# Dilated attention: the head-wise sums of squares of keys and queries as two products of rounded operands

## The chip, the cores and the metric

The kernel runs on one core of one Trainium2 chip. Its time is the device time of one execution in microseconds (us), and the lower it is the better. The engines are named as the profile names them: PE (matrix products) with PEld (its loads of stationary operands), DVE (vector), ACT (scalar functions), POOL (GpSimd) and SP (which issues the DMAs here).

## What is computed

The reference chains two blocks of two layers each over 512 tokens of 1024 channels. The change lies in the second layer's mixer, a dilated attention of 16 heads of 64 channels in three groups (window and dilation 128/1, 512/4, 2048/16). What matters of it is the norm of the queries and keys, head by head:

```python
def rms_norm(x, g):
    xf = x.astype(jnp.float32)
    y = xf * lax.rsqrt(jnp.mean(xf * xf, axis=-1, keepdims=True) + EPS)
    return (y * g.astype(jnp.float32)).astype(x.dtype)
...
    proj = (h @ w_in).reshape(B, S, N_DIL_GROUPS, 3, DIL_HEADS, DIL_HEAD_DIM)
    for gi, (window, dilation) in enumerate(DIL_GROUPS):
        q = rms_norm(proj[:, :, gi, 0], g_q[gi])
        k = rms_norm(proj[:, :, gi, 1], g_k[gi])
        v = proj[:, :, gi, 2]
        o, lse = dilated_group(q, k, v, pos, table, window, dilation)
```

## The kernel before

The stage is `dilated`. Five programs, one for each engine, run against one another through counting semaphores; each engine works strictly in the order in which its program is written. Nothing is scheduled by a planner.

Channels lie on the 128 partitions and the 512 tokens along the row, so one tile of 128x512 holds the queries (or keys) of two heads. There are 24 such pairs, p = 8g + j: eight pairs j in each of three groups g. Every weight comes as a unit of 128x512 through four slots: SP loads it (`w_raw`), ACT rounds it (`w_hi`, L2151), POOL subtracts to get the rest (`w_lo`, L1885), and PE multiplies three times with rounded operands of the type fp32r (hi by hi, lo by hi, hi by lo: L1958 to L1960 for queries and keys, L1988 to L1990 for values).

For each pair and for each of keys (k) and queries (q) the norm goes over five engines' steps:

- `project` on PE (two units, x = 0 and 1, twelve products each) fills PSUM bank 1 (k) or 0 (q);
- `raw` on DVE (L2296) copies the bank to `ks` or `qs`;
- `square` on ACT (L2170) writes the squares to `sq`, one buffer for both kinds, so a square waits until the other kind's sum is done (`ss_k`, `ss_q`);
- `square_sums` on PE (L1998) multiplies `sq` with `blk`, the constant 128x128 matrix `blk64` that adds up each head's 64 channels, in float32, into the same bank;
- `root` on ACT (L2179, L2181) makes the inverse root, and `scale` on DVE (L2304) applies it.

Work runs two pairs ahead. The iteration for pair p does, on PE: `score(p)`, the sum of the queries of pair p + 1, `project("k", p + 2)` in two halves, with the transposes `turn` of head 0's probabilities (L2025) between them and head 1's behind them, units of values if the pair has any (pairs 4, 5, 12, 13 and 20 on have none), `project("q", p + 2)`, and between its halves the sum of the keys of pair p + 2 and the weighted values (`outputs`, L2043). Group 0 has 256 keys to a block and does scores, turns and outputs twice in an iteration. On DVE `centre` (L2317, L2321) adds the bias to the scores and takes the maximum; on ACT `exps` (L2190) makes the probabilities, and `turn` on PE waits for them. In groups 1 and 2 `join` (L2355, L2360 or L2363) merges a pair's output with the groups before, and in group 2 `sums` (L2343, L2345, L2350) makes a reciprocal that `inverses` on ACT (L2210) spreads; `inverses` stands ahead of the keys' `root` in ACT's order. Where a new group begins, `rows_hi` (ACT, L2158) and `rows_lo` (DVE, L2288) make the group's reordered tokens, rows 0 to 3 at the end of pairs 5 and 13, rows 4 to 7 at the start of pairs 6 and 14. `hand_over` and `hand_back` carry the statistics of a group into the next one's order at pairs 5, 9, 13 and 17.

## Time and profile before

| | |
|---|---|
| median of three runs | 3398.91 us (3396.22 to 3399.67) |
| the profiled execution | 3395.23 us |
| its span, from first to last instruction | 3393.1 us |
| PE busy | 3199.9 us, 94% |
| DVE, ACT, POOL busy | 1940.1, 1262.1, 1278.8 us |
| the dilated stage in the trace | about 835 to 1450 us |
| granted PE clock, mean | 0.979 |

The page gives shares of the whole span. A change in one stage is read from that stage: from a view of its stretch, and from the order of time around the instructions that change. A row of the order of time has a start, a duration, the engine, the line, what is written from what, a count where rows are merged, and in brackets the idle time of the engine just before with what ended it. A float32 product shows as two records. Ends of PE's rows are modelled and overlap; what a product takes of PE is the time to the next start.

### The profile page before, as it was taken

To read this page: it belongs to the slowest core of one execution; us is meant where nothing else is said; L and a number is where in the kernel's file an instruction comes from. 1 tells how busy PE (TensorE), PEld (TensorE's weight loads), DVE (VectorE), ACT (ScalarE), POOL (GpSimd) and SP (SyncE) were. 2 spreads that over 40 slices of the span, in tenths; PEclk is the share of its full clock that TensorE was granted. 3 is DMA by queue.
4 is the path that set the end of the run, shared out by engine and by line. 5 is a ranking of instruction groups with operands and counts; after the bars stand their busy time and mean duration, and the time that the engine had idled before them with its cause. 6 is when DMAs were issued, how large, how long until landed. Compare 5 with 4: busy or idle time off the path is not lost.

```text
span 3393.1 us, 60215 instructions
## 1 busy us (share of the span) xinstructions
PE 3199.9 (94%) x24180; PEld 2445.2 (72%) x24180; DVE 1940.1 (57%) x2455; ACT 1262.1 (37%) x2222; POOL 1278.8 (38%) x729
## 2 busy tenths in 40 slices
PE   6899899999999989999999998888899999999998
PEld 4455578887777767778887876666678787478876
DVE  7357566555455464656556685555467455753345
ACT  3345432224455465532224434333322224232222
POOL 0034334444655544334444432000245443134443
PEclk9999999999999999999999999899999999999999
DMA  6334135443433433235443221000155343023322
GB/s 261 105 94 120 56 131 198 144 170 116 136 118 111 119 86 106 76 126 197 145 170 115 78 72 46 10 14 20 59 190 180 128 157 103 19 87 93 98 93 81
DMA packets 280625, 375.40 MB, mean 111 GB/s; under 512 B 59830, under 2 KB 208858, under 8 KB 269146
## 3 DMA queue, kind: packets, MB, share of 16 engines
q1 hardware_dynamic: 276056, 358.39, 33.3%
q10 hardware_dynamic: 4354, 13.98, 1.1%
q8 instruction: 155, 2.54, 0.3%
q14 instruction: 60, 0.49, 0.0%
HBM read 356.57 MB, written 15.73 MB: 110 GB/s over the span
## 4 chain that ended last, share of the span: by engine, by line
PE 71%; issue 9%; DVE 9%; POOL 3%; DVEq 3%; ACT 2%; ACTq 0%; DMA 0%; SPq 0%; POOLq 0%
PE ps L542 13%; PE ps L546 13%; PE ps L543 13%; POOL w_lo L530 3%; PE ps L1958 2%; PE ps L1959 2%; PE ps L1960 2%; PE ps L1229 2%; PE ps L1145 1%; PE ps L1988 1%; PE ps L1989 1%; PE ps L1990 1%; PE ps L1998 1%; PE ps L2959 1%; PE ps L2961 1%
## 5 line engine op out<-in xcount | busy, mean ns | idle before, releaser
L530 POOL TENSOR_TENSOR w_lo<-w_raw,w_hi 128x1024 fp32r<-128x1024 f32 x288 | 713.7, 2479 | 1022.2 <-ACT w_hi L521 1022.2
L542 PE MATMUL ps<-h_hi,w_hi 128*128 128x512 f32 x2304 | 906.8, 394 | 37.4 <-ACT h_hi L753 13.4
L543 PE MATMUL ps<-h_hi,w_lo 128*128 128x512 f32 x2304 | 903.5, 392 | 0.0
L546 PE MATMUL ps<-h_lo,w_hi 128*128 128x512 f32 x2304 | 825.8, 392 | 0.0
L521 ACT ACTIVATE w_hi<-w_raw 128x1024 fp32r<-128x1024 f32 x288 | 305.5, 1061 | 1091.7 <-PE ps L546 1061.7
L542 PEld LDWEIGHTS ps<-h_hi,w_hi 128*128 128x128 f32 x2304 | 436.7, 190 | 138.0 <-issue 29.5
L543 PEld LDWEIGHTS ps<-h_hi,w_lo 128*128 128x128 f32 x2304 | 437.0, 190 | 90.7
L546 PEld LDWEIGHTS ps<-h_lo,w_hi 128*128 128x128 f32 x2304 | 436.2, 189 | 91.8
L1885 POOL TENSOR_TENSOR w_lo<-w_raw,w_hi 128x512 fp32r<-128x512 f32 x208 | 270.6, 1314 | 316.8 <-ACT w_hi L2151 315.2
L915 DVE TENSOR_TENSOR h_lo<-big,h_hi 128x512 fp32r<-128x512 f32 x100 | 243.0, 2430 | 230.1 <-ACT h_hi L521 230.0
L705 DVE SCALAR_TENSOR_TENSOR big<-yT,cond,big 128x2048 f32<-128x2048 f32 x63 | 173.6, 2756 | 89.3 <-DMA yT<-in_ada_w 89.0
L2151 ACT ACTIVATE w_hi<-w_raw 128x512 fp32r<-128x512 f32 x204 | 126.3, 627 | 181.2 <-PE ps L1960 99.8
L1958 PE MATMUL ps<-h_hi,w_hi 128*128 128x512 f32 x368 | 158.6, 431 | 6.0 <-DVE dil_h_lo L2288 5.4
L2910 POOL TENSOR_TENSOR w_lo<-w_raw,w_hi 128x512 fp32r<-128x512 f32 x70 | 95.0, 1361 | 156.1 <-ACT w_hi L2833 155.9
L1960 PE MATMUL ps<-dil_h_lo,w_hi 128*128 128x512 f32 x368 | 145.9, 396 | 0.0
L1959 PE MATMUL ps<-h_hi,w_lo 128*128 128x512 f32 x368 | 145.9, 396 | 0.0
L2561 DVE TENSOR_SCALAR tmp<-ps,cols 128x512 f32<-128x512 f32 x44 | 35.6, 809 | 140.5 <-PE ps L546 135.0
L2190 ACT ACTIVATE tmp<-big 128x128 f32<-128x128 f32 (+1 forms) x192 | 82.0, 428 | 80.3 <-DVE big L2324 40.3
L3475 POOL TENSOR_TENSOR w_lo<-w_raw,w_hi 128x512 fp32r<-128x512 f32 x16 | 20.2, 1275 | 228.3 <-ACT w_hi L3846 228.3
L2959 PE MATMUL ps<-h_hi,w_hi 128*128 128x512 f32 x248 | 99.8, 402 | 4.3 <-DVE big L3285 2.2
L2961 PE MATMUL ps<-h_lo,w_hi 128*128 128x512 f32 x248 | 97.4, 393 | 0.0
L2960 PE MATMUL ps<-h_hi,w_lo 128*128 128x512 f32 x248 | 97.3, 392 | 0.0
(540 smaller groups left out, 5298.8 us busy)
## 6 DMA issues: line engine op xcount, KB each, us to landing
w_raw<-in_mlp_w SPq DMA_DIRECT2D x128, 512.0 KB, 3.6
yT<-in_ada_w SPq DMA_DIRECT2D x56, 1024.0 KB, 5.9
w_raw<-in_dil_w_in SPq DMA_DIRECT2D x192, 256.0 KB, 3.0
w_raw<-in_ffn_w_up SPq DMA_DIRECT2D x176, 256.0 KB, 3.0
w_raw<-in_ffn_w_down SPq DMA_DIRECT2D x44, 512.0 KB, 3.5
h_free<-in_ada_w SPq DMA_DIRECT2D x20, 1024.0 KB, 5.0
w_raw<-in_ab_w_in SPq DMA_DIRECT2D x70, 256.0 KB, 2.9
yT<-in_ada_w SPq DMA_DIRECT2D x32, 512.0 KB, 6.5
```

The source lines that it names most:

```text
L521: return self.nc.scalar.activation(dst, src, ACT.Copy)
L530: self.nc.gpsimd.tensor_tensor(self.w_lo[:, s, :], self.w_raw[:, s, :], self.w_hi[:, s, :].bitcast(F32), ALU.subtract).then_inc(sg["w_spli ...
L542: self.nc.tensor.matmul(out, w_hi, h_hi, start=start, stop=False)
L543: self.nc.tensor.matmul(out, w_lo, h_hi, start=False, stop=False)
L546: return self.nc.tensor.matmul(out, self.w_hi[:, s, lo:lo + P], self.h_lo[:, h, :], start=False, stop=stop)
L705: last = self.nc.vector.scalar_tensor_tensor(dst, src, self.cond[:, b, k:k + 1], dst, ALU.mult, ALU.add)
L915: nc.vector.tensor_tensor(self.h_lo[:, j, :], rhs(n), self.h_hi[:, j, :].bitcast(F32), ALU.subtract)\
L1885: nc.gpsimd.tensor_tensor(quarter(self.w_lo, n), quarter(self.w_raw, n), quarter(self.w_hi, n).bitcast(F32), ALU.subtract).then_inc(sg["w_ ...
L1958: nc.tensor.matmul(self.ps[:, bank, :], w_hi, self.h_hi[:, k, :], start=k == 0, stop=False)
L1959: nc.tensor.matmul(self.ps[:, bank, :], w_lo, self.h_hi[:, k, :], start=False, stop=False)
L1960: last = nc.tensor.matmul(self.ps[:, bank, :], w_hi, h_lo[:, k, :], start=False, stop=k == KT - 1)
L2959: nc.tensor.matmul(self.ps[:, i % 2, :], w_hi, self.h_hi[:, k, :], start=k == 0, stop=False)
```

## The change

ACT computes every square twice: as before into `sq` in float32, and again from the same source into `sq_hi`, of the rounded type fp32r (in a free sixth of `tmp`). The signal `sq_k` or `sq_q` comes with the second. DVE subtracts in a new step `square_rest`, `sq` less `sq_hi`, into `sq_lo`, which lies in the place of `sq`. PE multiplies `sq_hi` with `blk_r`, a rounded copy of `blk64` (exact, made once by ACT), and adds the product of `sq_lo` with `blk_r`, for which it waits on a new semaphore `sq_rest_k` or `sq_rest_q`. Nothing else is moved.

```diff
+        sq_hi = nc.alloc_sbuf_tensor_at("sq_hi", [P, SEQ], F32R, offset=self.at_tmp + 4 * 5 * SEQ)[:]
+        sq_lo = nc.alloc_sbuf_tensor_at("sq_lo", [P, SEQ], F32R, offset=self.at_big + 4 * 20480)[:]
+        blk_r = self.blk_r[:]
...
                 pe.wait_ge(sg[f"sq_{kind}"], sg.at(f"sq_{kind}", 8 * g + j + 1))
-                nc.tensor.matmul(self.ps[:, "qk".index(kind), :], blk, sq, start=True, stop=True).then_inc(sg[f"ss_{kind}"], 1)
+                nc.tensor.matmul(self.ps[:, "qk".index(kind), :], blk_r, sq_hi, start=True, stop=False)
+                pe.wait_ge(sg[f"sq_rest_{kind}"], sg.at(f"sq_rest_{kind}", 8 * g + j + 1))
+                nc.tensor.matmul(self.ps[:, "qk".index(kind), :], blk_r, sq_lo, start=False, stop=True).then_inc(sg[f"ss_{kind}"], 1)
...
-                nc.scalar.activation(sq, qs if kind == "q" else ks, ACT.Square).then_inc(sg[f"sq_{kind}"], 1)
+                nc.scalar.activation(sq, qs if kind == "q" else ks, ACT.Square)
+                nc.scalar.activation(sq_hi, qs if kind == "q" else ks, ACT.Square).then_inc(sg[f"sq_{kind}"], 1)
...
             round_to(6)
+            nc.scalar.activation(blk_r, self.c["blk64"][:], ACT.Copy)
             square("k", 0)
...
+            def square_rest(kind, p):
+                if p >= 24:
+                    return
+                v.wait_ge(sg[f"sq_{kind}"], sg.at(f"sq_{kind}", p + 1))
+                nc.vector.tensor_tensor(sq_lo, sq, sq_hi.bitcast(F32), ALU.subtract).then_inc(sg[f"sq_rest_{kind}"], 1)
...
             raw("k", 0)
             raw("q", 0)
+            square_rest("k", 0)
+            square_rest("q", 0)
...
             raw("k", 1)
+            square_rest("k", 1)
             scale("k", 1)
             raw("q", 1)
+            square_rest("q", 1)
...
                 raw("k", p + 2)
                 turned(g, j, 0, 1)
+                square_rest("k", p + 2)
...
                 if j == 5 and g < 2:
                     rows_lo(g + 1, range(4))
+                square_rest("q", p + 2)
                 evict(vb)
```

DVE, from the end of pair 5 to the start of pair 6, before: the raw query of pair 7 (`big<-ps`), the turn's copy, four rows of the next group (`dil_h_lo`), then the centring of pair 6.

```order
L2296 COPY big<-ps 128x512
L2398 COPY tmp<-ps 128x512
L2288 SCALAR_TENSOR_TENSOR dil_h_lo<-yT,mod,h_hi 128x512 x4
L2317 TENSOR_TENSOR big<-ps,big 128x512
L2321 TENSOR_REDUCE big<-big 128x2
```

The same place on DVE after the change:

```order
L2306 COPY big<-ps 128x512
L2414 COPY tmp<-ps 128x512
L2298 SCALAR_TENSOR_TENSOR dil_h_lo<-yT,mod,h_hi 128x512 x4
L2312 TENSOR_TENSOR sq_lo<-big,sq_hi 128x512
L2333 TENSOR_TENSOR big<-ps,big 128x512
L2337 TENSOR_REDUCE big<-big 128x2
```

The subtraction for the query of pair 7 stands behind the four rows and ahead of the centring.

DVE in group 2, second half of an iteration, before: the raw key, the turn's copy, the three small steps of `sums`, then the key's scaling.

```order
L2296 COPY big<-ps 128x512
L2398 COPY tmp<-ps 128x512
L2343 TENSOR_TENSOR big<-big 128x4x2
L2345 TENSOR_TENSOR big<-big 128x4x2
L2350 RECIPROCAL big<-big 128x8
L2304 SCALAR_TENSOR_TENSOR big<-big,small,tmp 128x512
```

The same place on DVE after the change:

```order
L2306 COPY big<-ps 128x512
L2414 COPY tmp<-ps 128x512
L2312 TENSOR_TENSOR sq_lo<-big,sq_hi 128x512
L2359 TENSOR_TENSOR big<-big 128x4x2
L2361 TENSOR_TENSOR big<-big 128x4x2
L2366 RECIPROCAL big<-big 128x8
L2320 SCALAR_TENSOR_TENSOR big<-big,small,tmp 128x512
```

The key's subtraction stands ahead of `sums`, so ahead of the reciprocal that `inverses` on ACT waits for.

PE in pair 4 (group 0), before: the last transposes of the first scores' probabilities, the second scores, the keys' sum and the weighted values.

```order
L2025 MATMUL ps<-c_ident,tmp 128x128 x4
L2010 MATMUL ps<-big 128x256 x4
L1998 MATMUL ps<-big,c_blk 128x512
L2043 MATMUL ps<-tmp,big 64x128 x8
L1958 MATMUL ps<-h_hi,w_hi 128x512
```

The same place on PE after the change:

```order
L2033 MATMUL ps<-c_ident,tmp 128x128 x4
L2018 MATMUL ps<-big 128x256 x4
L2004 MATMUL ps<-sq_hi,blk_r 128x512
L2006 MATMUL ps<-sq_lo,blk_r 128x512
L2051 MATMUL ps<-tmp,big 64x128 x8
L1964 MATMUL ps<-h_hi,w_hi 128x512
```

One product has become two, in the same place; the second has a wait of its own.

## Rows read from the trace of the kernel before

**Rows 1.** The page's first part: busy time, share of the span, instructions.

```profile
PE 3199.9 (94%) x24180; PEld 2445.2 (72%) x24180; DVE 1940.1 (57%) x2455; ACT 1262.1 (37%) x2222; POOL 1278.8 (38%) x729
```

**Rows 2.** Windows view of the stage: stretch, length, busy time, clock, DMA.

```profile
835.00:1450.00 615.00, 589.03 (x3195) 444.60 (x3195) 325.04 (x488) 329.61 (x774) 316.87 (x245) 0.99 0.37 106
```

**Rows 3.** Groups by line and shape: busy us, mean ns, idle before.

```profile
L1998 PE MATMUL ps<-big,c_blk 128*128 128x512 f32 x96 | 52.5, 628 | 3.6 <-ACT big L2170 3.6
```

**Rows 4.** The transposes' line L2025: idle before it, us and times, until.

```profile
  ACT tmp L2190: 24.3, 23
```

**Rows 5.** Order of time, PE: the float32 product and its neighbours.

```profile
942.14 1.13 PE L1998 MATMUL ps<-big,c_blk 128*128 128x512 f32 x2
943.20 1.09 PE L2043 MATMUL ps<-tmp,big 128*64 128x128 f32 x16
...
1106.38 1.02 PE L1998 MATMUL ps<-big,c_blk 128*128 128x512 f32 x2
1107.33 1.09 PE L2043 MATMUL ps<-tmp,big 128*64 128x128 f32 x16
1108.36 0.50 PE L1958 MATMUL ps<-h_hi,w_hi 128*128 128x512 f32 x1
1108.69 0.39 PE L1959 MATMUL ps<-h_hi,w_lo 128*128 128x512 f32 x1
1108.92 0.39 PE L1960 MATMUL ps<-dil_h_lo,w_hi 128*128 128x512 f32 x1
```

**Rows 6.** Order of time, ACT and PE: squares, and one sum behind its square.

```profile
835.87 0.63 ACT L2170 ACTIVATE big<-big 128x512 f32<-128x512 f32 x1 [3.61 <-DVE big L2296]
...
938.72 0.63 ACT L2170 ACTIVATE big<-big 128x512 f32<-128x512 f32 x1
...
991.08 0.63 ACT L2170 ACTIVATE big<-big 128x512 f32<-128x512 f32 x1
991.76 1.12 PE L1998 MATMUL ps<-big,c_blk 128*128 128x512 f32 x2
```

**Rows 7.** Order of time, ACT: the last square and what follows it.

```profile
1415.36 0.63 ACT L2170 ACTIVATE big<-big 128x512 f32<-128x512 f32 x1
1415.89 1.13 ACT L2216 ACTIVATE h_hi<-hT 128x512 fp32r<-128x512 f32 x2
```

**Rows 8.** Single lines (min/median/max ns), then two groups of the page.

```profile
L2374 DVE TENSOR_TENSOR h_lo<-hT,h_hi x8: 670/688/694, 1416.5 to 1448.9; 128x512 fp32r<-128x512 f32 x8
...
L2345 DVE TENSOR_TENSOR big<-big x16: 168/1110/1174, 1102.2 to 1442.1; 128x8 f32<-128x8 f32 x16
...
L1885 POOL TENSOR_TENSOR w_lo<-w_raw,w_hi 128x512 fp32r<-128x512 f32 x208 | 270.6, 1314 | 316.8 <-ACT w_hi L2151 315.2
...
L915 DVE TENSOR_TENSOR h_lo<-big,h_hi 128x512 fp32r<-128x512 f32 x100 | 243.0, 2430 | 230.1 <-ACT h_hi L521 230.0
```

**Rows 9.** Order of time, pair 11: sum, centring, last exponential, transposes.

```profile
1162.82 1.13 PE L1998 MATMUL ps<-big,c_blk 128*128 128x512 f32 x2
1162.94 0.69 DVE L2317 TENSOR_TENSOR big<-ps,big 128x512 f32<-128x512 f32 x1 [2.99 <-PE ps L2010]
1166.36 0.18 ACT L2190 ACTIVATION_READ_ACCUMULATOR tmp<-big 128x1 f32 x1
1166.60 0.66 PE L2025 MATMUL ps<-c_ident,tmp 128*128 128x128 f32 x4
```

**Rows 10.** Start of pair 6: rows on DVE, and a window behind them.

```profile
1023.58 5.67 DVE L2288 SCALAR_TENSOR_TENSOR dil_h_lo<-yT,mod,h_hi 128x512 fp32r<-128x512 f32 x4 [1.22 <-ACT h_hi L2158]
...
1027.00:1033.00 6.00, 5.78 (x25) 4.36 (x25) 4.93 (x8) 2.34 (x6) 0.00 (x0) 0.50 0.02 4
```

**Rows 11.** Order of time, pair 20: reciprocal on DVE, its user and the root.

```profile
1392.40 0.20 DVE L2350 RECIPROCAL big<-big 128x8 f32<-128x8 f32 x1
1392.63 0.63 ACT L2210 ACTIVATE big<-big 128x512 f32<-128x512 f32 x1 [1.53 <-DVE big L2350]
...
1393.69 0.67 ACT L2179 ACTIVATE tmp<-ps,eps 128x512 f32<-128x512 f32 x1
```

7 lines of the change are left out of this document (5 added, 2 removed).

## The prediction

> **What bounds the kernel now.** I read the page's busy times first, then the stretch from 835 to 1450 us, which holds the dilated stage, then the line of the product that is replaced, and last the order of time around it. The span is 3393.1 us, PE is busy for 94% of it [rows 1], and in the stage for 589 of 615 us at a granted clock of 0.99 [rows 2]. So PE sets the pace, and a microsecond taken from PE counts wherever nothing else ends a wait right behind it. The reader should see two things more. The product of the squares with `blk` is a float32 one, and every one of the 48 shows as two records, 96 in all, 52.5 us busy [rows 3]. And DVE and ACT, busy for about half of the stage [rows 2], end PE's waits at one place of each pair: the transposes of the first head's probabilities (`turn`, L2025), where an engine queue of PE stood 23 times for ACT's exponentials, 24.3 us in all, some of it counted for both queues [rows 4]. Pairs and their sums are numbered from 0 to 23, as in the code.
>
> **What a product costs, before and after.** The float32 product holds PE from its start to the next instruction: 943.20 - 942.14 = 1.06 us, or 1107.33 - 1106.38 = 0.95 us [rows 5]. A product of two rounded operands of the same 128x512 shape follows its neighbour by 1108.92 - 1108.69 = 0.23 us, and the first one after other weights by 1108.69 - 1108.36 = 0.33 us [rows 5]. Two of them cost 0.46 to 0.56 us. The saving lies between 0.95 - 0.56 = 0.39 and 1.06 - 0.46 = 0.60 us; I take 0.50, the middle, since both switches occur. If every one of the 48 counted, that were 24 us.
>
> **What the sum now waits for.** Before: DVE copies the raw product out (0.69 us), ACT squares it (0.63 us), and PE may start 0.68 us after the square's start (991.08 to 991.76) [rows 6]. After: ACT squares twice. Its next instruction starts 0.53 us behind a square (1415.36 to 1415.89) [rows 7], so the rounded square ends at 0.53 + 0.63 = 1.16 us. Then DVE subtracts; the same shape, two SBUF operands to a rounded one, takes 0.688 us in this stage [rows 8]. With 0.05 us between engines each way (991.08 + 0.63 to 991.76), the second product can start 1.16 + 0.05 + 0.69 + 0.05 = 1.95 us behind the square's start instead of 0.68. PE does the first product meanwhile. A sum whose PE turn comes 1.7 us or more behind the square therefore loses nothing. In 38 of the 48 it does: 938.72 to 942.14, 3.42 us [rows 5, 6], is typical. In ten it comes at 0.68 to 0.70 us, as at 991.08 to 991.76 (the first, this and the last square have rows, [rows 6, 7]): the opening's first key (square at 835.87) and second query (880.29), the keys and queries of pairs 6 and 7 (991.08, 1000.84, 1012.04, 1021.80), and the queries of pairs 14, 15, 22 and 23 (1203.72, 1222.31, 1398.28, 1415.36). There no value units lie between on PE. Such a sum ends at 1.95 + 0.23 = 2.18 us where it ended at 0.68 + 1.0: a loss of 0.5 us instead of a gain.
>
> **Where the saving is taken back.** In the groups with dilation 4 and 16 the centring of the scores on DVE starts when the scores are done (L2317 at 1162.94, behind the scores that end at 1162.82). ACT's exponentials end 3.6 us later, at 1166.54, and PE arrives at its transposes at 1166.60 [rows 9]. A cheaper sum of the queries lies between the scores and these transposes, so PE only arrives 0.5 us earlier and waits. This holds for the queries of pairs 9 to 13 and 16 to 21, eleven sums, and for pair 5's, where copies of the values come ahead of the centring: twelve sums with no gain. Credits of queries: pairs 0, 2, 3, 4 and 8, 5 x 0.5. The keys' sum lies in the second half of a pair, with only PE work behind it, and counts: 17 x 0.5 (pairs 1 to 5, 8 to 13, 16 to 21). The keys of pairs 14, 15, 22 and 23 I put with the losses below. Together 22 x 0.5 = **11.0 us gained** (8.6 to 13.2).
>
> **Losses.** (1) Five of the ten exposed sums (keys 0, 6 and 7, queries 1 and 6), 0.5 each, 2.5 us. The subtraction can also meet a GpSimd instruction: the 128x8 additions at L2345 take 0.168 us at least and 1.110 us in the middle [rows 8], so a wait of up to one GpSimd instruction, 1.314 us in the mean [rows 8]. I take 0.3 on average, 1.5 us more: 4.0 (2.5 to 9.0).
> (2) Pair 7's query. The code puts its subtraction behind the four `rows_lo` of DVE, which run 5.67 us from 1023.58 [rows 10]. PE took the first projection of the next group row by row between them; now it stands before the second product of the sum until all four rows and the subtraction are done, about 1030.1, and then does twelve projections, at the granted clock of 0.50, the lower level of 1.2 GHz, that the stretch behind its gaps already had [rows 10]. But the next transposes wait for DVE anyway, so I take 2.0 (1 to 4). (3) Pair 15's query, the same place one group on: 1.4 (0.5 to 2.5). (4) Pair 14's query: DVE centres the next scores 1.3 us later and a hand-over of the statistics waits for that, less its key's 0.5: 1.0 (0.5 to 2).
> (5) Pairs 22 and 23. DVE does the keys' subtraction ahead of the running sums, whose reciprocal (1392.40) releases `inverses` on ACT (1392.63, after 1.53 us of waiting); ACT's root of the keys (1393.69) is queued behind that [rows 11]. The rounded square delays this by 0.53 us and the subtraction by some 0.6, so the root, the scaling, the join and the raw query come 1.1 us later, and the query's own subtraction holds the centring by 0.9 more: 2.0 and 1.8 us, 3.8 (2.4 to 5).
> (6) ACT's rounding of weights behind each square comes 0.53 us later and the subtraction can push back the copies of values before a centring: 1.1 (0 to 3). The other subtractions and second squares cost nothing, since DVE and ACT idle for 290 and 285 us of the stage [rows 2]; without that cover they would cost 48 x 0.69 and 48 x 0.53 us. The copy of `blk64` runs once while ACT waits: nothing.
> Sum: 4.0 + 2.0 + 1.4 + 1.0 + 3.8 + 1.1 = **13.3 us lost**. Net: +2.3 us. The profiled execution took 3395.2 us; the runs' median is 3398.9 us, so I forecast 3398.9 + 2.3 = 3401 us.
>
> **Rivals.** *GpSimd and DVE collide* (slower): of the operations on DVE only those with two SBUF operands stretch; the same subtraction takes 2.43 us in other stages, beside longer GpSimd instructions [rows 8]. If each exposed subtraction waits 1.3 us instead of 0.3 (5 x 1.0), and two of those ahead of the copies of values (2 x 1.2) too, the sum becomes 2.3 + 7.4, 3408.6 us; with more than 4.5 us of such waits it is measurably slower. For it: GpSimd is busy for half of the stage [rows 2]. Against it: the subtraction is released straight by ACT, ahead of the next weights that ACT rounds for GpSimd. The Trainium skill (SBUF — State Buffer, "Who interferes with whom") says that a VectorE instruction with two SBUF inputs and a GpSimd instruction that reads SBUF block one another fully, whichever is first; by that rule the trace's 0.168 and 1.110 us are one instruction alone and behind another, and both appear.
> *PE's time counts more than I allow* (faster): if the exponentials move up with PE, because their pairs are reached earlier by another chain, and the losses stay at their lower ends (6.9 us), the twelve swallowed sums give 6 us more: 11 + 6 - 6.9 = 10.1 us gained, 3389 us. Against it: 1166.54 and 1166.60 [rows 9].
> *All is hidden or the second product is slow*: a product of rounded operands at the float32 price would add up to 48 us; the rows at 0.23 us [rows 5] rule it out, so it has no share.
>
> **How the numbers follow.** Forecast 0.62, collision 0.25, faster 0.13. About 0.2%, 6.8 us, can be told from no change here: below 3392.1 or above 3405.7 us. So faster 0.13, same 0.62, slower 0.25. The ends of the terms do not all meet: all good is 6.9 - 13.2, all bad 25.5 - 8.6. The range reaches 6 us down and 11 us up, to 3393 and 3410 us, taking in the collision but not the faster rival.
>
> **What would show it.** The two products at about 0.5 us together and the stage's PE busy time down by some 20 us, while PE's waits for DVE and ACT grow by as much: at the second product ten times, at the transposes of the first head, and for some 7 us where the rows of the second group are made. I am wrong if the transposes' waits don't grow with the saving, if the ten sums show no wait for DVE, or if PE waits for weights (`w_lo`) in the stage, which it hardly does now.

## The result, and the profile after

The changed kernel took 3411.02 us (median of 7 runs, 3406.05 to 3416.12), the kernel before 3399.59 us beside it: a ratio of 1.0032, 95% interval 1.002 to 1.0044. That is 11.4 us slower, where 2.3 us had been forecast, and just outside the range, which ended at 3410 us. A repeat (e5 below) gave 1.0038 (1.0026 to 1.005), 11.3 us.

The page of the changed kernel, busy time (answers to [rows 1]):

```profile
PE 3199.4 (94%) x24180; PEld 2456.5 (72%) x24180; DVE 1985.8 (58%) x2503; ACT 1287.0 (38%) x2271; POOL 1285.8 (38%) x729
```

Its stage in the windows view (answers to [rows 2]; the figure ahead of the DMA share is the granted clock):

```profile
835.00:1450.00 615.00, 570.76 (x3130) 443.66 (x3128) 363.85 (x524) 347.28 (x805) 322.81 (x242) 0.96 0.37 105
```

PE is busy 18 us less in the same 615 us, as forecast, and the stage is slower all the same: its clock fell from 0.99 to 0.96. The groups by line in the stage (busy us, mean ns, idle before), for the two products that answer to [rows 3], and the subtraction:

```profile
L2004 PE MATMUL ps<-sq_hi,blk_r 128*128 128x512 f32 x48 | 23.6, 491 | 9.7 <-ACT sq_hi L2179 9.7
L2006 PE MATMUL ps<-sq_lo,blk_r 128*128 128x512 f32 x48 | 20.8, 432 | 13.8 <-DVE sq_lo L2312 13.8
...
L2312 DVE TENSOR_TENSOR sq_lo<-big,sq_hi 128x512 fp32r<-128x512 f32 x48 | 42.3, 882 | 33.1 <-ACT sq_hi L2179 33.1
```

What ended the idle time (us, times; both of PE's queues counted) at the second product's line L2006, and at the transposes' line L2033, which answers to [rows 4]:

```profile
  DVE sq_lo L2312: 31.3, 23
...
  ACT tmp L2199: 30.0, 26
```

By the groups, PE waits 9.7 + 13.8 = 23.5 us at the sums, where it was 3.6 [rows 3], and the transposes wait longer. What the page does not say is what comes behind such a wait. The order of time on DVE and PE in the opening, from the first copy of a raw product to the second sum:

```profile
836.53 1.29 DVE L2306 COPY big<-ps 128x512 f32<-128x512 f32 x2 [3.14 <-PE ps L651]
...
838.46 0.50 PE L2004 MATMUL ps<-sq_hi,blk_r 128*128 128x512 f32 x1 [1.96 <-ACT sq_hi L2179]
839.18 0.50 PE L2006 MATMUL ps<-sq_lo,blk_r 128*128 128x512 f32 x1 [0.22 <-DVE sq_lo L2312]
...
840.31 0.63 PE L1996 MATMUL ps<-w_lo,h_hi 128*128 128x512 f32 x1
840.74 0.63 PE L1994 MATMUL ps<-w_hi,h_hi 128*128 128x512 f32 x1
...
846.71 0.48 PE L2004 MATMUL ps<-sq_hi,blk_r 128*128 128x512 f32 x1
847.02 0.39 PE L2006 MATMUL ps<-sq_lo,blk_r 128*128 128x512 f32 x1
847.25 0.39 PE L1994 MATMUL ps<-w_hi,h_hi 128*128 128x512 f32 x1
```

The window over the rows in the middle:

```profile
840.00:846.00 6.00, 6.00 (x20) 4.94 (x18) 1.11 (x1) 2.14 (x4) 1.53 (x2) 0.50 0.31 87
```

Behind the wait the products of the values follow one another every 0.43 us; from 847 us on it is 0.23 again. The window gives the granted clock as 0.50, the level of 1.2 GHz. In the kernel before, PE waits 1.44 us at this place (order of time, DVE and PE):

```profile
835.15 1.29 DVE L2296 COPY big<-ps 128x512 f32<-128x512 f32 x2 [3.14 <-PE ps L648]
...
836.55 1.12 PE L1998 MATMUL ps<-big,c_blk 128*128 128x512 f32 x2 [1.44 <-ACT big L2170]
```

and the same window has 1.00:

```profile
840.00:846.00 6.00, 6.00 (x33) 4.78 (x32) 0.00 (x0) 2.89 (x6) 1.31 (x2) 1.00 0.23 73
```

The stage has two stretches of such 0.43 us steps before, and nine after, two of them in the opening; by the granted clock of the trace 13.7 us of the stage are at 1.2 GHz before, and 44.4 us after. The second kind of place is a wait that was there before and has become longer, as at the transposes of pairs 10 and 12. Order of time on PE, before:

```profile
1144.38 0.66 PE L2025 MATMUL ps<-c_ident,tmp 128*128 128x128 f32 x4 [1.15 <-ACT tmp L2190]
...
1190.14 0.66 PE L2025 MATMUL ps<-c_ident,tmp 128*128 128x128 f32 x4 [1.14 <-ACT tmp L2190]
```

The window around the second of them, before:

```profile
1190.00:1204.00 14.00, 12.99 (x82) 9.98 (x82) 8.40 (x13) 7.97 (x20) 7.50 (x6) 1.00 0.27 78
```

Order of time on PE at the same transposes, after, with two of the projections that follow:

```profile
1151.51 0.66 PE L2033 MATMUL ps<-c_ident,tmp 128*128 128x128 f32 x4 [2.02 <-ACT tmp L2199]
...
1197.34 0.66 PE L2033 MATMUL ps<-c_ident,tmp 128*128 128x128 f32 x4 [2.00 <-ACT tmp L2199]
...
1198.56 0.63 PE L1966 MATMUL ps<-dil_h_lo,w_hi 128*128 128x512 f32 x1
1198.99 0.63 PE L1964 MATMUL ps<-h_hi,w_hi 128*128 128x512 f32 x1
```

The same window, after, and one behind the transposes of pair 10:

```profile
1151.00:1156.00 5.00, 4.49 (x24) 3.82 (x25) 2.27 (x6) 4.84 (x16) 0.53 (x1) 1.00 0.18 49
...
1190.00:1204.00 14.00, 12.00 (x61) 9.34 (x60) 9.31 (x14) 8.46 (x26) 7.78 (x7) 0.88 0.31 85
```

Both waits grew from 1.15 or 1.14 us to 2.0. Behind pair 12's the clock fell, and behind pair 10's it held.

The Trainium skill (TensorE: Matmul & The Clock Gate, "HAM oscillation — how this bites in real kernels") tells of a kernel whose waits put TensorE back to the slow clock, so that each piece of work behind a wait starts slowly. The rows of the opening agree, with 0.43 us a step against 0.23, and those of pair 10 show that it doesn't happen behind every wait of this kind; that page's example waits for DMA, here it is ACT and DVE.

**How the kernels are compared.** Two numbers stand for each run: the median against the kernel before on the same chip, and the stage alone in the profile, from the first copy of a raw product on DVE to the first score product of pair 23 on PE. Before that is 1429.93 - 835.15 = 594.8 us, after 1444.38 - 836.53 = 607.9 us, 13.1 us more. The second number is needed because unchanged stages differ from one execution to the next: the time from the last score to the end of the span lay between 1956 and 1977 us. One of these stretches, with the same instructions in every kernel, in the windows view of e1 below:

```profile
2100.00:2700.00 600.00, 541.57 (x10704) 416.62 (x10704) 343.92 (x561) 190.06 (x304) 154.84 (x70) 0.96 0.24 81
```

and of e18:

```profile
2100.00:2700.00 600.00, 543.44 (x10796) 417.84 (x10797) 335.74 (x557) 187.49 (x304) 149.69 (x68) 0.93 0.24 79
```

So the time of a single execution says little about some microseconds, and each one's own mean clock says more: over 339 executions, taken kernel by kernel, the time falls by 2.0 us for each 0.001 of mean granted clock (a straight line through the differences from each kernel's own mean; correlation -0.83).

### The profile page after: what moved, and what is told of

The parts are those of the page before. It is cut to its first block, busy times and chain, and to the rows that moved or that the text cites. A ratio compares the mean times of both kernels' runs of the same rounds, so it can differ in the third digit from the quotient of the medians.

```text
span 3411.0 us, 60312 instructions
## 1 busy us (share of the span) xinstructions
PE 3199.4 (94%) x24180; PEld 2456.5 (72%) x24180; DVE 1985.8 (58%) x2503; ACT 1287.0 (38%) x2271; POOL 1285.8 (38%) x729
## 4 chain that ended last, share of the span: by engine, by line
PE 69%; issue 9%; DVE 9%; POOL 3%; ACT 3%; DVEq 3%; ACTq 0%; DMA 0%; POOLq 0%; SPq 0%
PE ps L545 13%; PE ps L546 13%; PE ps L549 13%; PE ps L1964 2%; PE ps L1966 2%; PE ps L1965 2%; POOL w_lo L533 2%; PE ps L1148 1%; PE ps L1994 1%; PE ps L1996 1%; PE ps L1995 1%; PE ps L2981 1%; PE ps L1232 1%; PE ps L2982 1%; PE ps L2983 1%
## 5 line engine op out<-in xcount | busy, mean ns | idle before, releaser
L545 PE MATMUL ps<-h_hi,w_hi 128*128 128x512 f32 x2304 | 905.3, 393 | 36.6 <-ACT h_hi L756 13.1
```

What stands on the lines that cost most here:

```text
L545: self.nc.tensor.matmul(out, w_hi, h_hi, start=start, stop=False)
```

## The experiments

All have 9 to 12 executions, beside 23 to 35 of the kernel before. "Stage" is the stage of the profile, less the 594.8 us of before; "to pair 0" and "to pair 8" are the same difference up to the first scores of these pairs; the clock is the mean over the executions, with that of the kernel before beside it. The changed kernel's repeat stands first.

| run | median less before, us | ratio, interval | to pair 0 | to pair 8 | stage | clock, before |
|---|---|---|---|---|---|---|
| e5 the changed kernel | +11.3 | 1.0038 (1.0026 to 1.0050) | +3.9 | +4.6 | +13.6 | .9728, .9781 |
| e1 first sum late | +0.6 | 1.0006 (.9993 to 1.0019) | -1.1 | -2.1 | +2.9 | .9766, .9783 |
| e13 the same again | +1.0 | 1.0006 (.9991 to 1.0020) | -0.9 | -1.5 | +7.5 | .9757, .9771 |
| e2 kept busy | +5.0 | 1.0013 (1.0002 to 1.0025) | -0.2 | -1.4 | +5.1 | .9788, .9783 |
| e10 only opening busy | +10.6 | 1.0034 (1.0021 to 1.0047) | +0.4 | +1.1 | +10.1 | .9741, .9772 |
| e7 before, square twice | +11.3 | 1.0032 (1.0016 to 1.0047) | +4.7 | +8.3 | +12.5 | .9763, .9781 |
| e3 no rest | -1.0 | .9995 (.9982 to 1.0008) | +3.4 | +1.7 | +0.4 | .9754, .9783 |
| e4 one product | -13.6 | .9959 (.9948 to .9970) | -1.2 | -8.2 | -15.2 | .9761, .9783 |
| e15 rest of keys alone | +0.3 | 1.0009 (.9995 to 1.0023) | +3.2 | +2.5 | +7.2 | .9747, .9771 |
| e8 rest first | +8.4 | 1.0026 (1.0011 to 1.0040) | +3.9 | +3.9 | +12.1 | .9745, .9781 |
| e14 queries 10 to 13 late | +8.5 | 1.0032 (1.0017 to 1.0046) | +3.9 | +4.5 | +13.3 | .9738, .9771 |
| e6 all moved | +4.0 | 1.0009 (.9998 to 1.0021) | -1.4 | -5.8 | +0.1 | .9751, .9781 |
| e9 sums covered | +1.0 | .9999 (.9987 to 1.0012) | -0.3 | -6.7 | +0.5 | .9741, .9772 |
| e16 three moves | +4.9 | 1.0017 (1.0005 to 1.0029) | -1.1 | -2.4 | +6.0 | .9758, .9771 |
| e11 shifted, 7 products | +18.8 | 1.0047 (1.0030 to 1.0065) | +5.5 | +4.6 | +13.4 | .9719, .9772 |
| e12 shifted, 14 products | +17.0 | 1.0049 (1.0034 to 1.0065) | +7.9 | +5.6 | +14.4 | .9718, .9772 |
| e17 covered keys | -2.6 | .9989 (.9973 to 1.0005) | +0.6 | -1.9 | -3.4 | .9775, .9774 |
| e18 covered keys and queries | +7.6 | 1.0020 (1.0004 to 1.0036) | +0.8 | -2.5 | +1.6 | .9747, .9774 |

The theory formed after the first comparison: most of the loss is not the waits at the sums but the time at 1.2 GHz behind longer waits (the clock theory). The rival: the waits and the extra work themselves (the latency theory).

### Is it the clock? The changed kernel again, and a kernel kept busy

**e5**, no edit.

> The changed kernel once more, beside the kernel before on one chip, so that each execution's time can be set against its own granted clock. Clock theory (the longer waits at the sums lower TensorE's granted clock, and most of the loss is time at 1.2 GHz): 8 to 13 us over the kernel before, its executions at a median clock near 0.973 against 0.978 to 0.979, the slower of them those with the lower clock; at equal clock it lies within 4 us of the kernel before. Behind equal waits the clock will not fall at the same places as in the first profile. Latency theory (the waits themselves and the extra work on ScalarE and VectorE are the loss): 8 to 13 us over before as well, but at equal clock still 8 or more.

Its executions have a clock of 0.9728 in the mean, the kernel before's 0.9781. At 2.0 us for each 0.001 that is 10.6 of the 11.2 us between the two means; at equal clock, by that line, 0.6 us are left. The clock theory's expectation holds but for its last sentence: the stretches at 1.2 GHz stood behind the same waits as in the first profile.

**e2** fills the waits with repeated products whose result nobody reads.

```diff
+                if kind == "q" and p in (14, 15):
+                    pe.wait_ge(sg["v_out"], sg.at("v_out", 8))
+                    keep_busy(3, 6)
                 pe.wait_ge(sg[f"sq_{kind}"], sg.at(f"sq_{kind}", 8 * g + j + 1))
+                for _ in range({7: 26, 15: 22}.get(p, 0) if kind == "q" else 0):
+                    nc.tensor.matmul(self.ps[:, "qk".index(kind), :], blk_r, sq_hi, start=True, stop=True)
                 nc.tensor.matmul(self.ps[:, "qk".index(kind), :], blk_r, sq_hi, start=True, stop=False)
...
-                pe.wait_ge(sg["probs"], sg.at("probs", n + 1))
...
+                if hh == 0 and u == 0 and 8 * g + j in (4, 10, 12, 15):
+                    keep_busy(6, 7)
+                pe.wait_ge(sg["probs"], sg.at("probs", n + 1))
...
+            keep_busy(4, 8)
             square_sums("k", 0)
```

> The changed kernel with every wait left where it is, but PE repeats products of rounded operands whose result nobody reads ahead of waits that were followed by half clock: at the opening (8), at the sums of queries 14 and 15 (6 each), between the two products of the sums of queries 7 and 15 (26 and 22) and ahead of the transposes of pairs 4, 10, 12 and 15 (7 each). Clock theory: the nine stretches at half clock, 28.6 us together, shrink to under 12 us, and the time falls 6 to 9 us under the changed kernel, to 2 to 6 us over the kernel before. Latency theory: no gain, since no wait is shorter; 11 to 13 us over the kernel before, or more for the repeats.

The repeats for queries 7 and 15 stand ahead of the first of the two products, behind the wait for its square, and not between the two.

The stage in its windows view:

```profile
835.00:1450.00 615.00, 586.95 (x3271) 455.88 (x3270) 372.60 (x533) 351.86 (x819) 325.00 (x244) 1.00 0.37 106
```

At a clock of 1.00 the stage is 8.0 to 8.5 us shorter than the changed kernel's, though it does more products and waits for the same work of ACT and DVE. The latency theory, which expected no change, falls. The median agrees: 5.0 us over the kernel before, where the changed kernel's repeat is 11.3 over it. The 5.1 us of the stage that stay hold the waits themselves and what the repeated products overhang, so by these profiles the low clock costs 8 us of the 13 or more.

### The opening

**e1** and **e13** (the same kernel twice) move one sum.

```diff
-            square_sums("k", 0)
             for x, m in enumerate((16, 19, 22, 37, 40, 43)):
...
                 values(rows_of(0, x, 1))
+                if x == 0:
+                    square_sums("k", 0)
```

> The changed kernel, but in the opening PE does the first unit of values ahead of the first keys' sum instead of behind it, so that the square and the subtraction are done when PE comes. Clock theory (what the prediction left out: a longer wait of PE is followed by a stretch at the lower level of the granted clock): the 1.96 and 0.22 us of waiting at the opening go away, and so do the 5.5 us at half clock behind them; 4 to 5 us under the changed kernel, so 6 to 7 us over the kernel before. Latency theory (PE only loses what it waits): 1 to 1.5 us under the changed kernel, some 10 us over the one before.

> The changed kernel with only the opening's first sum moved behind the first unit of values, once more. Its first profile ran through the waits of 1.97, 1.47, 2.02 and 2.52 us at full clock, while the kernel with the opening kept busy fell to 1.2 GHz at the same waits; is that a property of the kernel or of that one execution? A property: within 4 us of the kernel before again, and in the profile at most one of these four waits has a stretch at 1.2 GHz behind it. Chance: 5 to 9 us over the kernel before, and two or more of the four have one.

**e10** leaves the sum where it is and puts eight repeated products ahead of it.

```diff
+            keep_busy(4, 8)
             square_sums("k", 0)
...
```

> The changed kernel with eight repeated rounded products (1.8 us, into a bank that nobody reads) ahead of the opening's first sum, over the wait of 1.96 us; nothing else. Clock theory: the opening does not fall to 1.2 GHz, the first score is reached 3 to 6 us earlier than in the changed kernel, and the whole is 4 to 6 us under it if only the opening changes, or 8 to 12 us under it if, as in the kernel with the first sum late, the later stretches behind waits of 1.5 to 2.5 us go as well. Latency theory: no change, or slower by what the eight products overhang.

All three reach pair 0 without the stretch at 1.2 GHz, 3.0 to 5.0 us earlier than the changed kernel and its repeat. In e1 the clock then also held behind waits of 1.97, 1.47, 2.02 and 2.52 us; in e13 it fell behind three of these four. The same place in both in the order of time on PE, e1 first:

```profile
1118.70 0.42 PE L2074 MATMUL ps<-c_ident,big 16*128 16x16 f32 x4 [1.47 <-DVE big L2404]
...
1120.69 0.39 PE L1964 MATMUL ps<-h_hi,w_hi 128*128 128x512 f32 x1
1120.92 0.39 PE L1965 MATMUL ps<-h_hi,w_lo 128*128 128x512 f32 x1
```

and e13:

```profile
1119.03 0.42 PE L2074 MATMUL ps<-c_ident,big 16*128 16x16 f32 x4 [1.47 <-DVE big L2404]
...
1121.59 0.63 PE L1966 MATMUL ps<-dil_h_lo,w_hi 128*128 128x512 f32 x1
1122.02 0.63 PE L1964 MATMUL ps<-h_hi,w_hi 128*128 128x512 f32 x1
```

One wait, one program, two clocks: between the two executions the stage differs by 7.5 - 2.9 = 4.6 us. Of my two readings of e1 the repeat decides for chance as to the profile, but its median again lay within 1 us of the kernel before, which belongs to the other. Both of e1's own forecasts missed: the clock theory said 6 to 7 us over the kernel before, the latency theory some 10, and it came out 0.6 over. e10 missed the clock theory's total as well, 0.8 us under the changed kernel's repeat where 4 to 6 or 8 to 12 were expected; its profile has no stretch at 1.2 GHz in the opening and all the later ones of the changed kernel, and its stage is 3.0 us shorter than the changed kernel's. Why moving the sum helps the median by more than 10 us and filling the wait by 1 is not shown.

**e7** is the kernel before, float32 product and all, with each square computed twice.

```diff
+                nc.scalar.activation(self.tmp[:, 5, :], qs if kind == "q" else ks, ACT.Square)
                 nc.scalar.activation(sq, qs if kind == "q" else ks, ACT.Square).then_inc(sg[f"sq_{kind}"], 1)
```

> The kernel before with its float32 product, but every square computed twice (the first one thrown away), so that each sum is released about 0.54 us later and nothing else is changed. Latency theory: ten exposed sums by 0.54 us, 4 to 6 us over the kernel before at an unchanged clock. Clock theory: 7 to 14 us over before, median clock 0.001 to 0.004 lower, and the opening at 1.2 GHz behind a wait of about 2.0 us at the first sum in place of 1.44.

Its opening in the order of time on PE:

```profile
838.17 1.12 PE L1998 MATMUL ps<-big,c_blk 128*128 128x512 f32 x2 [1.96 <-ACT big L2171]
...
840.15 0.63 PE L1988 MATMUL ps<-w_hi,h_hi 128*128 128x512 f32 x1
840.57 0.63 PE L1989 MATMUL ps<-w_hi,dil_h_lo 128*128 128x512 f32 x1
```

A second square on ACT, 0.54 us each time, costs by itself as much as the whole change, 11.3 us, where ten waits of 0.54 us make 5.4. To pair 0 alone it is 4.7 us. In the opening, then, it is the second square on ACT and the clock behind it, not the new products and not the subtraction. Over the whole, its stage waits 4.7 us longer than before, and I put 7.7 us more down to the low clock (an estimate, worked out as under "Why the prediction was wrong"). The executions show less of it: their mean clock is 0.0018 lower, which at 2.0 us for each 0.001 is 3.6 of the 11.6 us between the means, so that a comparison at equal clock leaves 8 us unexplained here.

### Which subtractions, and where

**e3** drops the subtraction, and the second product takes the rounded square again; **e15** does so for the queries only.

```diff
-                pe.wait_ge(sg[f"sq_rest_{kind}"], sg.at(f"sq_rest_{kind}", 8 * g + j + 1))
-                nc.tensor.matmul(self.ps[:, "qk".index(kind), :], blk_r, sq_lo, start=False, stop=True).then_inc(sg[f"ss_{kind}"], 1)
+                nc.tensor.matmul(self.ps[:, "qk".index(kind), :], blk_r, sq_hi, start=False, stop=True).then_inc(sg[f"ss_{kind}"], 1)
...
```

> The changed kernel without the subtraction on DVE: the second product takes the rounded squares again, so the sums lack the rest (this part of the computation is left out and a part counted twice). Both squares on ACT and both products on PE stay. If the subtraction and the waits for it are the cause: the 31 us of idle time at the second product go, pairs 6 and 14 lose their 5 to 6 us waits, and the time is 0 to 6 us under the kernel before. If ACT's second square is the cause: 8 us or more over the kernel before.

> The changed kernel without the subtraction for the queries; their second product takes the rounded square again, so that the queries' sums lack their rest. The keys are as in the changed kernel. Without any subtraction the stage was 12.6 us shorter than the changed kernel's. If the queries' subtractions are the cause (behind the row remainders in pairs 5 and 13, beside GpSimd in queries 10 to 13): 9 to 13 us under the changed kernel. If it is the subtraction's own time, wherever it stands: 5 to 7 us, half of it. If the keys': under 3 us.

**e4** keeps one rounded square and one rounded product.

```diff
-                nc.tensor.matmul(self.ps[:, "qk".index(kind), :], blk_r, sq_hi, start=True, stop=False)
-                pe.wait_ge(sg[f"sq_rest_{kind}"], sg.at(f"sq_rest_{kind}", 8 * g + j + 1))
-                nc.tensor.matmul(self.ps[:, "qk".index(kind), :], blk_r, sq_lo, start=False, stop=True).then_inc(sg[f"ss_{kind}"], 1)
+                nc.tensor.matmul(self.ps[:, "qk".index(kind), :], blk_r, sq_hi, start=True, stop=True).then_inc(sg[f"ss_{kind}"], 1)
...
-                nc.scalar.activation(sq, qs if kind == "q" else ks, ACT.Square)
                 nc.scalar.activation(sq_hi, qs if kind == "q" else ks, ACT.Square).then_inc(sg[f"sq_{kind}"], 1)
...
```

> One square on ACT, straight to the rounded type, one product of rounded operands, no subtraction: the rest of the squares is left out of the sums. It measures what the cheaper product gives by itself. If the saving on PE is real wherever PE sets the pace: 22 sums at 0.6 us and the ten exposed ones at 0.6, some 16 to 20 us under the kernel before. If cheaper products only turn into waits or into half clock: within 5 us of the kernel before.

Without any subtraction the stage is 12.6 us shorter than the changed kernel's 607.9, without the queries' 5.9 us. That is half for half, the second case of e15; its median, 11 us under the changed kernel's, belongs to the first case, the queries', so the two measures don't agree. e4 falls short of its 16 us by 2.4, and shows that a rounded product pays where nothing is released late: its opening waits 1.44 us as before, and to pair 0 it gains 1.2 us. From the score of pair 8 to that of pair 13 it gains 0.60 to 0.66 us a pair, the price of one of the pair's two cheaper products: there the query's saving is waited away at the transposes, and costs nothing, as I had predicted. The transposes of pair 10 in e3, order of time on PE (those of pair 12 wait the same 1.56 us):

```profile
1147.75 0.66 PE L2032 MATMUL ps<-c_ident,tmp 128*128 128x128 f32 x4 [1.56 <-ACT tmp L2198]
```

So their wait goes from 1.14 or 1.15 us (before) to 1.56 (the shorter products alone) to 2.00 or 2.02 (with the subtraction, 1.75 us each for queries 10 to 13 beside GpSimd).

**e8** puts the queries' subtraction ahead of the row remainders (pairs 5 and 13); **e14** takes that of queries 10 to 13 out of GpSimd's way.

```diff
+                square_rest("q", p + 2)
                 if j == 5 and g < 2:
                     rows_lo(g + 1, range(4))
-                square_rest("q", p + 2)
```

> The changed kernel with one swap: VectorE subtracts the query's rest ahead of the four row remainders in pairs 5 and 13, instead of behind them. The waits of 6.36 and 5.48 us at the second product of queries 7 and 15 fall under 1 us; the next projections still wait for the row remainders, as they did in the kernel before (1.74 us at 1025.36). Latency theory: 1 to 3 us under the changed kernel. Clock theory: 3 to 8 us under it, since two of the longest stretches at 1.2 GHz go or get shorter.

```diff
-                square_sums("q", p + 1)
+                if p not in (9, 10, 11, 12):
+                    square_sums("q", p + 1)
...
                 project("k", p + 2, 0)
+                if p in (9, 10, 11, 12):
+                    square_sums("q", p + 1)
...
                 centre(g, j, 0, 0)
+                if p in (9, 10, 11, 12):
+                    square_rest("q", p + 1)
                 centre(g, j, 0, 1)
...
-                square_rest("q", p + 2)
+                if p not in (8, 9, 10, 11):
+                    square_rest("q", p + 2)
```

> The changed kernel with the subtraction of queries 10 to 13 (1.75 us each beside GpSimd) behind the next pair's first centring, and their sums behind the half of key projection that follows. If that collision, which holds up the copies of the values and the first centrings, is what makes the waits at the transposes of pairs 10, 12, 13 and 15 grow to 2 us: these waits fall to 1.2 to 1.6 us, the stretch at 1.2 GHz behind the one of pair 12 goes, and the stage from its first copy to its last score is 2 to 5 us shorter than in the changed kernel. If not: within 1.5 us of the changed kernel.

Both remove the wait they aim at, and the next thing is late. In the changed kernel query 7's second product waited 6.36 us (order of time on PE):

```profile
1035.41 0.79 PE L2006 MATMUL ps<-sq_lo,blk_r 128*128 128x512 f32 x1 [6.36 <-DVE sq_lo L2312]
```

In e8 it waits 0.22, and the first projection behind it 1.60 for the rows:

```profile
1031.09 0.49 PE L2006 MATMUL ps<-sq_lo,blk_r 128*128 128x512 f32 x1 [0.22 <-DVE sq_lo L2312]
1033.18 0.47 PE L1964 MATMUL ps<-h_hi,w_hi 128*128 128x512 f32 x1 [1.60 <-DVE dil_h_lo L2298]
```

The stage gains 1.0 to 1.5 us, the latency theory's figure; the median gains 2.9. In e14 the transposes of pairs 10 and 12 no longer wait 2 us, but the sum of query 14 waits 2.48 us in place of 1.61, and the hand-back of pair 9 2.34 in place of 1.47 (order of time on PE):

```profile
1127.65 0.60 PE L2074 MATMUL ps<-c_ident,big 16*128 16x16 f32 x4 [2.34 <-DVE big L2406]
```

The stage is within 0.4 us of the changed kernel's two, and the median 2.9 us under its repeat, inside both intervals. The collision with GpSimd is there, and moving it gives the stage nothing.

### Moving all of it

**e6** moves five things: e1's sum; the queries' sums behind `project("k", p + 2, 0)` and the outputs; group 0's key sums behind the outputs; `square_rest("q", p + 1)` behind the first `centre`; `inverses` behind `root("k", p + 2)`. **e9** is e6 without the move of the subtraction, which only goes ahead of `rows_lo` as in e8, and with the queries' sums ahead of the outputs. **e16** is e1, e8 and e14 in one. What e6 adds to e1's edit:

```diff
-                square_sums("q", p + 1)
+                if p == 22:
+                    square_sums("q", p + 1)
...
                     outputs(0, p - 1, 1)
+                if p != 22:
+                    square_sums("q", p + 1)
...
-                    square_sums("k", p + 2)
                     outputs(g, j, 0)
+                    square_sums("k", p + 2)
...
-                inverses(g, j)
...
                     root("k", p + 2)
+                    inverses(g, j)
...
                 centre(g, j, 0, 0)
+                if 1 <= p < 22:
+                    square_rest("q", p + 1)
...
-                square_rest("q", p + 2)
+                if p == 21:
+                    square_rest("q", p + 2)
```

> The changed kernel with the products at other places: the opening's first sum behind the first unit of values, each query's sum behind the next pair's first half of key projection (but for pair 22), the key's sum of group 0 behind the outputs, the query's subtraction behind the next pair's first centring, the wide reciprocals behind the key's root. Same instructions, same counts. If the products' saving is real (0.3 to 0.4 us each) and the loss is the waits at exposed sums and what the clock does behind them: 8 to 16 us under the kernel before, clock 0.979 or more, no wait of more than 2 us at a sum. If the saving were eaten by something else (rounding on ScalarE, the subtraction on VectorE), it stays within 4 us of the kernel before.

> The changed kernel with the opening's first sum behind the first unit of values, each query's sum behind the next pair's first half of key projection (but for pair 22), the key's sum of group 0 behind the outputs, the wide reciprocals behind the key's root, and the query's subtraction where it was, only ahead of the four row remainders in pairs 5 and 13. Unlike the kernel with all moved, no subtraction stands between two centrings, so the waits of 2.88 and 2.30 us at the second product there should be gone. If sums are what must be covered: 4 to 12 us under the kernel before, median clock 0.977 or more, idle time at the two products of the sums under 6 us in all. If the clock falls behind other waits (transposes, row remainders) regardless: within 5 us of the kernel before, clock 0.974 to 0.976.

> Three moves in one, all else as in the changed kernel: the opening's first sum behind the first unit of values, the query's subtraction ahead of the row remainders in pairs 5 and 13, and queries 10 to 13 with their subtraction behind the first centring and their sum behind half a key projection. If the moves add up: 2 to 6 us under the kernel before, the stage from its first copy to its last score 3 to 7 us shorter than the kernel before's. If the waits only pass on to the next (transposes, row remainders) and the clock falls there: within 3 us of the kernel before.

None has its median under the kernel before's, so the hopes of 8 to 16, 4 to 12 and 2 to 6 us under it all failed. In e6 and e9 the idle time at the sums falls from 23.5 to 7.9 and 1.4 us, and pair 8 is reached 6 to 7 us earlier than before, but by the end of the stage that has been given back at other waits: e9 stands 3.43 us at the hand-back of pair 13 and 3.87 us at the rows of group 2. Their mean clocks, 0.9751 and 0.9741, are lower than before's: waits passed on still lower the clock.

### Does the moment of a wait matter?

**e11** puts 7 repeated products ahead of the first score, and **e12** 14.

```diff
+                if p == 0:
+                    keep_busy(4, 7)
                 score(g, j, 0)
...
```

> The changed kernel with seven repeated rounded products (1.6 us) ahead of the first score, in a place where TensorE is busy before and behind: every later wait comes 1.6 us later and keeps its length. If the length of a wait alone decides whether the clock falls: 1 to 2 us over the changed kernel, the same stretches at 1.2 GHz. If it also hangs on when the wait falls: other stretches behind the waits of 1.98, 1.47, 2.02, 2.00 and 2.49 us, and a time 6 us under to 5 us over the changed kernel.

> The same with fourteen repeated rounded products (3.2 us). Length alone: 3 to 4 us over the changed kernel, the same stretches at 1.2 GHz. Moment too: other stretches than in the changed kernel and than with seven, and a time 5 us under to 7 us over the changed kernel.

With 7 all the stretches of the changed kernel come back behind the same waits, so there the moment did not matter. With 14 those behind 1.97 us (990.93) and 1.47 us (1126.36) are gone and one at the transposes of pair 10 is new. Both stages are within 1.5 us of the changed kernel's; the medians are 7.4 and 5.7 us over its repeat's, more than the 1.6 and 3.2 us of the products, and the later, unchanged stages of e11's profile took 13.8 us more than before's. Unsettled, then.

### Rounded products only where they are covered

**e17** uses them for the keys of pairs 2 to 5 and 8 to 23; **e18** also for the queries of pairs 2 to 5, 8 to 13 and 16 to 21. All other sums keep one square and the float32 product.

```diff
+        SPLIT = {"k": [2, 3, 4, 5, *range(8, 24)], "q": []}
...
+                if p not in SPLIT[kind]:
+                    nc.tensor.matmul(self.ps[:, "qk".index(kind), :], self.c["blk64"][:], sq, start=True, stop=True).then_inc(sg[f"ss_{kind}"], 1)
+                    return
...
```

> Only the keys' sums of pairs 2 to 5 and 8 to 23, which come late enough on TensorE, are done by the two rounded products; the other keys and all queries keep the float32 product with one square. If a covered product saves 0.31 to 0.40 us and costs nothing elsewhere: 20 of them, 6 to 8 us under the kernel before at an unchanged clock (0.977 to 0.979). If the keys' subtractions and second squares slow the stage through VectorE and ScalarE even there, as the run with the keys' rest alone suggests (its stage 6.8 us longer than without any): within 2 us of the kernel before.

> The same, and the queries' sums of pairs 2 to 5, 8 to 13 and 16 to 21 by the two rounded products as well; float32 products stay in the opening and in the sums that come at once behind their square (keys and queries 6 and 7, queries 14, 15, 22, 23). If the queries' savings are swallowed by the transposes, as I predicted, and the subtractions of queries 10 to 13 hold back the centrings: 0 to 5 us over the kernel with the keys alone, so 8 under to 1 over the kernel before. If the queries' products pay too: 1 to 4 us under the one with the keys alone. In both, nothing of the opening's 3.4 us loss and no wait of 5 or 6 us at a second product.

The stage of e17 and the stretch around the transposes of pair 12, windows view:

```profile
835.00:1450.00 615.00, 583.80 (x3216) 446.70 (x3215) 355.14 (x510) 340.41 (x797) 324.47 (x247) 0.99 0.37 107
1190.00:1204.00 14.00, 12.74 (x82) 10.06 (x82) 10.47 (x14) 8.69 (x23) 7.71 (x6) 1.00 0.29 83
```

The transposes of pairs 10 and 12 in e17, order of time on PE:

```profile
1145.64 0.66 PE L2037 MATMUL ps<-c_ident,tmp 128*128 128x128 f32 x4 [1.14 <-ACT tmp L2206]
...
1190.62 0.66 PE L2037 MATMUL ps<-c_ident,tmp 128*128 128x128 f32 x4 [1.14 <-ACT tmp L2206]
```

The same windows of e18, and the stretch around the transposes of pair 10:

```profile
835.00:1450.00 615.00, 578.65 (x3192) 446.80 (x3191) 363.14 (x522) 346.26 (x807) 326.03 (x246) 0.98 0.37 106
1190.00:1204.00 14.00, 12.81 (x66) 10.15 (x66) 9.08 (x13) 8.75 (x24) 6.80 (x5) 0.88 0.29 85
...
1145.00:1152.00 7.00, 6.66 (x33) 5.59 (x34) 3.66 (x7) 6.35 (x18) 2.69 (x3) 1.00 0.10 34
```

The waits at the hand-back of pair 9 and at the transposes of pairs 10, 12 and 15 in e18, order of time on PE:

```profile
1119.56 0.42 PE L2078 MATMUL ps<-c_ident,big 16*128 16x16 f32 x4 [1.49 <-DVE big L2410]
...
1145.34 0.66 PE L2037 MATMUL ps<-c_ident,tmp 128*128 128x128 f32 x4 [1.97 <-ACT tmp L2206]
...
1191.19 0.66 PE L2037 MATMUL ps<-c_ident,tmp 128*128 128x128 f32 x4 [2.02 <-ACT tmp L2206]
...
1267.02 1.12 PE L2037 MATMUL ps<-c_ident,tmp 128*128 128x128 f32 x4 [2.53 <-ACT tmp L2206]
```

This is the clearest pair of the study. With the keys alone the waits at these transposes are those of the kernel before, the two stretches at 1.2 GHz stand where they stood before and are shorter, and the stage is 3.4 us shorter. Not all of that is the keys': PE waits 5.2 us longer in the stage than before, so that most of what 20 cheaper products save (6.6 us, an estimate worked out as in the next section) is waited away. Adding the covered queries takes 5 us more off PE's busy time and makes the stage 5.1 us longer, the whole by 10 us in the median. That is outside both of e18's cases. e17 stayed short of its 6 to 8 us; it is the only version with the rest whose median lies under the kernel before's, by 2.6 us, and its interval takes in no change. e4, which leaves the rest out, is the fastest, 13.6 us under before.

Where e18 loses against e17 can be read from score to score. From pair 8 on the clock fell behind three more waits: the hand-back of pair 9 (1.49 us, in e17 0.59), the transposes of pair 12 (2.02) and those of pair 15 (2.53, in e17 1.69). Each time the next score comes 1.9 to 2.0 us later than in e17. Behind the transposes of pairs 10 and 11 the clock held, and the scores of pairs 11 and 12 lose 0.4 us each: there the waits grew by 0.8 us, which takes the key's saving along with the query's.

## Why the prediction was wrong

**The step that failed: waits were priced by their length, and the clock was left as it stood.** The stage can be taken apart into three. Its windows view, before and after:

```profile
835.15:1429.93 594.78, 570.13 (x3085) 429.75 (x3085) 312.00 (x467) 321.17 (x748) 311.18 (x241) 0.99 0.38 108
...
836.53:1444.38 607.85, 564.67 (x3084) 438.73 (x3085) 359.11 (x515) 345.50 (x796) 322.03 (x241) 0.96 0.37 106
```

PE stands idle for 24.7 us before and 43.2 after: 18.5 us more. Of its busy time 10.8 us lie at 1.2 GHz before, and 35.0 after; half of that, 5.4 and 17.5 us, I put down to the clock, an estimate from the steps of 0.43 and 0.23 us. So the low clock costs 12.1 us more, and what is left, PE's work at 2.4 GHz, is 17.6 us less. The saving on PE and the growth of the waits are both near what was forecast (some 20 us each) and all but cancel. The third part is the loss, and the prediction had put it at nothing. In the repeat e5 the waits are 17.6 us longer, the low clock costs 13.8 us more, and the work is 17.8 us less.

**The twelve swallowed queries.** Here that step shows first. The twelve sums were put down as no gain and no cost. That the saving would be waited away was right, and in e4, where nothing is released late, it costs nothing. With the second square and the subtraction the waits at the transposes of pairs 10 and 12 grew from 1.14 us to 2.0, by more than the query's own saving, and the clock fell behind pair 12's and two others, where what follows ran at 0.43 us a product. Between pairs 8 and 23 e17 gains 3.4 - 1.9 = 1.5 us, and e18 loses 1.6 + 2.5 = 4.1: the step priced at 0 cost 5.6 us between these two profiles. For the whole stage, e18 against e17 waits 5.2 us longer, loses 6.7 us to the low clock and saves 6.7 us of work. A part of this can be chance of the one execution, as e1 and e13 show with 4.6 us between them; the medians of twelve executions each lie 10 us apart.

**The opening.** Priced at a loss of 0.5 for key 0 and credits for the rest, it cost 3.4 and 3.9 us up to pair 0, against 0.6 and 0.8 in e17 and e18, which keep the old sum there. e7 shows the cause: the second square's 0.54 us, and 1.2 GHz behind the longer wait. I had allowed for the low clock at pair 7's query alone [rows 10], as a state that stood there anyway, and nowhere as something that the change itself brings about.

**The gain per product.** 0.50 us was taken from bounds of 0.39 and 0.60. In e17 the scores of pairs 8 to 12 each come 0.37 to 0.42 us sooner behind the one before, with one cheaper key between them, so 22 products are 8.6 us, the lower end, and not 11.0. The second product follows the first by 0.31 to 0.34 us, not by the 0.23 that the sum took.

**The exposed sums.** The working there held: ten waits for DVE, the second product 0.72 to 0.86 us behind the first in eight of them, query 7's and query 15's behind the rows (6.36 and 5.48 us). From pair 0 to the end the changed kernel loses 9.65 us, e18, with float32 products at these sums, 0.85: 8.8 us for what terms (1) to (5), without key 0, put at 11.7.

**The sum by these sizes**: 11.7 is replaced by 8.8, 11.0 by 8.6, the two zeros by 5.6 and 2.8, with 1.1 for term (6) and 0.5 for key 0 dropped as part of the opening: 8.8 + 2.8 + 5.6 + 1.1 - 8.6 = 9.7 us, against 11.4 in the median and 13.1 in the profile's stage. Some 3.4 us of the stage stay open in this sum. A part of them lies with the covered keys: 20 at 0.39 us make 7.8, and from pair 0 on e17 gained 4.0.

That the clock is the larger part is shown by e2, where holding it gives 8 us back though ACT and DVE release nothing sooner. The executions of e5 fit it, where 10.6 of 11.2 us go with their mean clock; those of e7 and e10 fit it less, with 8 and 5 us left at equal clock. Which waits the clock falls behind, no run here settles.

**The rivals.** The collision with GpSimd gave a time near the measured one, 3408.6 us, but came near by chance. Its main condition was that the exposed subtractions wait 1.3 us for GpSimd; at the ten exposed sums they took 0.68 to 0.82 us in the changed kernel, so they met nothing, and the 1.5 us that term (1) allowed for it were not needed either. The collisions fell on covered sums: 1.75 us for each of queries 10 to 13, some 1.14 for nine keys. e14 moves the four queries' subtractions, the transposes' wait goes down to 0.58 us, and the stage gains nothing. The faster rival is out.

## What to carry to other kernels

Where one engine sets the pace and its granted clock falls behind its waits, time taken off it ahead of a wait is not free even if it is "only" waited away: the wait gets longer, and the work behind it may run at half speed. Price every wait that a change makes longer by what stands behind it, not only by its length, and use a cheaper but later-released operation only where nothing stands waiting. Even then expect little: with the keys of e17, covered as they are, the median is 2.6 us under before and the interval takes in no change. And when a change is worth a few microseconds, look at each execution's own clock, time the stage from its own first instruction, and take its idle time, its time at the low clock and its work apart.

## What was unexpected of the hardware

- The length of a wait alone does not tell whether the clock falls. Behind 1.97 us at the transposes of pair 4 it fell in the repeat of the changed kernel and not in e1; behind 2.39 us at the same place it fell in e7 and not in the kernel before; behind 1.47 us at the hand-back of pair 9 it fell in e13 and not in e1. In the changed kernel's own profile it fell behind 2.00 us at the transposes of pair 12 and held behind 2.02 at those of pair 10.
- Within one kernel an execution's time follows its mean clock: the kernel before ran from 3386.0 us at 0.983 to 3405.8 us at 0.976 on one chip.
- On the price of a product: at 1.2 GHz a rounded 128x512 product follows its neighbour by 0.43 us, at 2.4 GHz by 0.23.
